# Four modulation products moved from the first layer's attention heads to the second layer's

### Which function is being tuned?

```python
def modulation(cond, w_ada, b_ada):
    mod = jnp.dot(jax.nn.silu(cond), w_ada) + b_ada
    return jnp.split(mod, 6, axis=-1)
...
    h = rms_norm(x, lp['norm1_g']) * (1 + scale) + shift      # shift1, scale1
...
def finish_layer(x, o_mla, o_conv, o_na, gate1, shift2, scale2, gate2, lp):
    mix = jnp.concatenate([o_mla..., o_conv, o_na...], axis=-1)
    x = x + gate1 * jnp.dot(mix, lp['w_out'])
    h = rms_norm(x, lp['norm2_g']) * (1 + scale2) + shift2
    return x + gate2 * grouped_moe(h, ...)
...
        sh1, sc1, g1, sh2, sc2, g2 = modulation(c_ctx, w_ada[l], b_ada[l])   # and the same with c for the latents
```

### Which lines change?

The last four pairs (those of layer 1 with scale2 and gate2) move from turns 7 to 10 of the first layer's heads to turns 2, 4, 6 and 8 of the second layer's. In that layer the rows are turned at turn 10 instead of turn 3, and the bias and the gain that come before are made in turn 9. The store of keys is issued ahead of the rows' store in that layer. The staging place of the rows is a part of `xn` instead of `biased`, so that a wait of VectorE at score group 8 falls away. The second layer keeps eight rotating banks until its group opens, then seven.

```diff
+LAST_TURNS, ROWS_TURN = (2, 4, 6, 8), (3, 10)
+OWN_PAIRS = len(LATER_PAIRS) - len(LAST_TURNS)
+OWN_ROWS = 6 - len(LAST_TURNS) // 2
 def pairs_after(n, what, i=0):
     if n:
-        return []
+        return [LATER_PAIRS[OWN_PAIRS + LAST_TURNS.index(i)]] if what == "turn" and i in LAST_TURNS else []
...
-    return LATER_PAIRS[first:first + count]
+    return LATER_PAIRS[:OWN_PAIRS][first:first + count]
...
         if i == 3:
-            order += heads_transposed(1) + [("rows",)]
+            order += heads_transposed(1)
+        if i == ROWS_TURN[n]:
+            order += [("rows",)]
...
-        around, i = BANKS - 1 if n == 0 else BANKS, 0
+        kept, i = n == 0, 0
         for key in psum_plan(n):
             if key[0] == "group":
-                b = BANKS - 1
+                b, kept = BANKS - 1, True
             else:
-                b, i = i % around, i + 1
+                b = i % (BANKS - kept)
+                i = b + 1
...
-        mod_rows = biased[0:4 * 2 * KC, 0, 0, 0:P]
+        mod_rows = xn[0:4 * 2 * KC, 2, HEADS * VD + NAH * NAD:HEADS * VD + NAH * NAD + P]
...
                     modulation(l, pairs_after(n, "turn", i))
-                close_modulation(l)
+                    if not pairs_after(n, "turn", i):
+                        close_modulation(l)
...
-                        if (g, t) == (8, 1):
-                            dve.wait_ge(sems["rows_stored"], nth(l, "rows_stored", 16))
...
-                    if i == 2:
+                    if i == ROWS_TURN[n] - 1:
                         if n == 0:
                             dve.wait_ge(*once_read(l, ("turn", LATER_PAIRS.index((0, PAIRS - 1)) // GROUP)))
-                            ada_bias(l, 0, 2, 2)
+                            ada_bias(0, 2, 6)
                             dve.wait_ge(mods_made, 2)
+                        else:
+                            dve.wait_ge(*once_read(l, ("turn", len(LATER_PAIRS) // GROUP - 1)))
+                            ada_bias(n, OWN_ROWS, 6)
+                            dve.wait_ge(mods_made, 4)
                         gain(l, modT[:, n, 4, :, :], V_N2, 4, 2)
...
                 if n == 0:
-                    dve.wait_ge(*once_read(l, ("turn", len(LATER_PAIRS) // GROUP - 1)))
-                    for m in range(1, DEPTH):
-                        ada_bias(l, m, 0, 2)
-                    dve.wait_ge(mods_made, DEPTH + 1)
+                    dve.wait_ge(*once_read(l, ("turn", OWN_PAIRS // GROUP - 1)))
+                    ada_bias(1, 0, OWN_ROWS)
+                    dve.wait_ge(mods_made, 3)
```

More of the change, by code:

```diff
@@ L238, in psum_plan @@
         pairs(pairs_after(n, "turn", i))
-    order += [("turn", p) for p in open_group]
+        if not pairs_after(n, "turn", i):
+            order += [("turn", p) for p in open_group]
+            open_group.clear()
     order += [("out", 0, 0), ("mix", 3), ("mix", 4), ("out", 1, 0), ("shift",)]
@@ L753, in _, with store_keys @@
                     .then_inc(sems["na_cache_loaded"], 16)
+                def store_keys():
+                    pool.wait_ge(sems["heads_normed"], nth(l, "heads_normed", 3))
+                    pool.dma_start(new_nak[n].rearrange("p (h n) -> p h n", h=NAH), qk[:, 3, :, 0:NAD]) \
+                        .then_inc(sems["keys_stored"], 16)
+                    root(l, "conv", TILES)
+                if n:
+                    store_keys()
                 pool.wait_ge(*once_read(l, ("rows",)))
@@ L760, in _ @@
                 pool.dma_start(G, mod_dram[n][0].partition_broadcast(P)).then_inc(sems["gate1_loaded"], 16)
[L761 to L764, removed]
+                if n == 0:
+                    store_keys()
                 pool.wait_ge(*once_full(l, ("O", len(GROUPS) - 1)))
@@ L2110, in _, with ada_bias @@
                 .then_inc(cond_ready, 1)
[L2111 to L2115, removed]
+            def ada_bias(n, lo, hi):
+                out = modT[:, n, lo:hi, :, :]
+                bias_ = vecs[:, n, V_ADA + lo * KC:V_ADA + hi * KC].rearrange("p (m c) -> p m c", c=KC)
                 dve.tensor_tensor(out, out, middle(bias_, 2), ALU.add) \
@@ L2133, in _ @@
                     dve.wait_ge(*once_read(l, ("mod", *FIRST_PAIRS[-1])))
-                    ada_bias(l, 0, 2, 1)
+                    ada_bias(0, 0, 2)
                     dve.wait_ge(mods_made, 1)
```

### What does the profiler show before the change?

One profiled execution on the slowest core, in us unless ns is written; L12 is line 12 of the kernel. 1 busy time (PEld: TensorE's weight loads), 2 busy tenths in 40 slices (PEclk: granted clock), 3 DMA queues, 4 the chain that ended last, 5 costly groups with the idle time before them and its releaser, 6 DMA issues.

```text
span 1145.4 us, 14964 instructions
## 1 busy us (share of the span) xinstructions
PE 1085.2 (95%) x5668; PEld 864.1 (75%) x5668; DVE 881.7 (77%) x1077; ACT 701.5 (61%) x921; POOL 228.2 (20%) x213
## 2 busy tenths in 40 slices
PE   5899899999899999999999999889899999999996
PEld 2677556688778888888878877678878888888884
DVE  1368555674699999899975888865679999899894
ACT  2334265543487788888855357661278788887880
POOL 2201312011232221222101042211205121221100
PEclk9999899998999999999999998979899999999998
DMA  9866688845589999999952332113599999999971
GB/s 379 337 259 265 239 340 309 324 186 202 234 334 359 370 382 390 366 388 383 397 237 60 129 126 64 48 66 139 207 342 370 357 389 381 369 373 376 373 294 56
DMA packets 54298, 320.66 MB, mean 280 GB/s; under 512 B 11626, under 2 KB 11738, under 8 KB 19280
## 3 DMA queue, kind: packets, MB, share of 16 engines
q1 hardware_dynamic: 38448, 276.59, 62.6%
q0 software_dynamic: 15776, 43.08, 10.1%
HBM read 313.40 MB, written 25.44 MB: 296 GB/s over the span
## 4 chain that ended last, share of the span: by engine, by line
PE 75%; DVE 14%; DMA 3%; ACT 3%; issue 2%; POOL 1%; SPq 0%; DVEq 0%; POOLq 0%; ACTq 0%
PE bank L1272 40%; PE bank L901 6%; DVE w_lo L2427 5%; PE bank L1172 5%; PE bank L919 4%; PE bank L884 3%; DMA ring<-wring_dram 3%; PE bank L1031 3%; PE bank L962 2%; PE bank L996 2%; PE bank L1264 2%; PE bank L891 2%; PE bank L1208 1%; PE bank L929 1%; PE bank L1345 1%
## 5 line engine op out<-in xcount | busy, mean ns | idle before, releaser
L2427 DVE TENSOR_TENSOR w_lo<-ring,w_hi 128x2048 fp32r<-128x2048 f32 x192 | 436.4, 2288 | 42.7 <-ACT w_hi L1703 42.6
L1703 ACT CAST w_hi<-ring 128x2048 fp32r<-128x2048 f32 x192 | 367.2, 1917 | 35.2 <-PE bank L1272 34.8
L1272 PE MATMUL bank<-w_hi,hgT_hi 128*128 128x512 f32 x512 | 203.9, 398 | 6.5 <-issue 4.6
L1272 PE MATMUL bank<-w_hi,hgT_lo 128*128 128x512 f32 x512 | 200.9, 392 | 0.0
L1272 PE MATMUL bank<-w_lo,hgT_hi 128*128 128x512 f32 x512 | 200.8, 392 | 0.0
L812 POOL DMA_INDIRECT y_rows<-y,y_at x26 | 48.2, 1854 | 352.8 <-ACT y L1734 332.5
L1272 PEld LDWEIGHTS bank<-w_hi,hgT_hi 128*128 128x128 f32 x512 | 96.9, 189 | 27.4 <-issue 8.1
L1272 PEld LDWEIGHTS bank<-w_hi,hgT_lo 128*128 128x128 f32 x512 | 96.9, 189 | 20.5
L1272 PEld LDWEIGHTS bank<-w_lo,hgT_hi 128*128 128x128 f32 x512 | 97.1, 190 | 19.3
L1272 PE MATMUL bank<-w_hi,hidT_hi 128*128 128x512 f32 x256 | 102.3, 400 | 0.0
L1272 PE MATMUL bank<-w_hi,hidT_lo 128*128 128x512 f32 x256 | 100.2, 391 | 0.0
(11 more groups left out here) (303 smaller groups left out, 1817.8 us busy)
## 6 DMA issues: line engine op xcount, KB each, us to landing
ring<-wring_dram SPq DMA_DIRECT2D x258, 1024.0 KB, 8.2
y_rows<-hg POOLq DMA_DIRECT2D x6, 1024.0 KB, 6.2
kT<-mod_dram POOLq DMA_DIRECT2D x4, 1024.0 KB, 8.6
late<-y_rows POOLq DMA_DIRECT2D x4, 1024.0 KB, 14.6
ring<-wring_dram SPq DMA_DIRECT2D x4, 832.0 KB, 10.4
h_rows<-h_tok POOLq DMA_DIRECT2D x6, 512.0 KB, 2.9
ring<-wring_dram SPq DMA_DIRECT2D x4, 640.0 KB, 10.7
bias<-na_bias_dram POOLq DMA_DIRECT2D x32, 64.0 KB, 6.6
```

The lines of the kernel that those rows point to most:

```text
L1272: mm = pe.matmul(b[:, :], a, w[m], start=(start and k == 0), stop=(stop and k == 2))
L1703: act.copy(w_hi[:, q, :], in_ring(l, expert_slot(e, i))).then_inc(hi_made[q], 1)
L2427: dve.tensor_tensor(w_lo[:, q, :], in_ring(l, expert_slot(e, i)), w_hi[:, q, :], ALU.subtract) \
```

### What were the times without the change?

| | us |
|---|---|
| median of three runs | 1150.25 (1146.23 to 1150.77) |
| the profiled execution, its time | 1147.22 |
| its span in the profile | 1145.4 |
| TensorE busy | 1085.2 (95%) |
| VectorE busy | 881.7 (77%) |
| ScalarE busy | 701.5 (61%) |
| GpSimd busy | 228.2 (20%) |
| share of the chain that ended last: TensorE, VectorE, DMA, ScalarE | 75%, 14%, 3%, 3% |
| first layer's heads and start of the output projection, from about | 140 to 241 |
| second layer's, from about | 653 to 776 |

### Did it help?

The edit cost 0.85% of the run time.

The changed kernel took 1159.93 us (median of 4 runs, 1157.48 to 1160.59) against 1149.6 us for the kernel before, run beside it. The ratio is 1.0085 with a 95% interval of 1.0057 to 1.0112: 0.85% slower, some 10 us. The profiled execution took 1160.59 us with a span of 1158.8 us.

A forecast was written before the change was run, and what follows sets the result against it. It took TensorE and, where that idles, short VectorE and ScalarE chains as the bound. The first layer's -3.7 us and the second's 8.5 to 12 gave +4.8 to +8; it took +5: 1155 us, 8 in 10 between 1146 and 1163.

The forecast's parts named there:

- a sum that reached +8: Whole kernel: the first layer's -3.7 us plus the second layer's 8.5 to 12 us, from +4.8 to +8 us; +5 taken.
- Turn 9: the statistics begin 3 to 5 us later, because the copy comes only behind the split of w_out.: Second layer's heads, turn 9: VectorE waits for the turned group's copy, so the convolution statistics start 3 to 5 us later.
- The pairs of turns 4 and 8 cost 1.85 us each, that of turn 6 nothing.: Second layer's heads: turns 4 and 8 cost 1.85 us each; turn 6 falls before a VectorE chain with idle TensorE.
- The pair of turn 2 costs 1.85 to 3.6 us.: Second layer's heads, turn 2: the pair lands where six matmuls take 3.09 instead of 1.57 us, costing 1.85 to 3.6.
- the way to the other side: Second layer: pairs fill idle time and lift slow stretches, saving some 8 us, about 1144 us; over 0.5% faster given 0.14.
- The sum in the second layer is 8.5 to 12 us.: Second layer's heads: the pairs of turns 2, 4, 6, 8 and turn 9's later statistics together cost 8.5 to 12 us.
- The first layer gives 3.7 us back, and nothing from the pairs of turns 9 and 10, which run beside the chain.: First layer's heads: pairs of turns 7 and 8 are on the chain, 3.7 us; behind them VectorE's convolution statistics carry it.
- The smaller load on the DMA queue buys nothing.: First layer's heads: the smaller DMA load gains nothing, as no load is on the chain there.

### Why was the prediction right in direction and place, and wrong in a step?

The forecast was 1155 us, between 1146 and 1163, as a cost in the second layer's heads less a smaller gain in the first layer's. The kernel took 1159.93 us against 1149.6. The direction and the place of the cost were right; the forecast rise of 5 us was half of the measured one. It was taken at the low end of a sum that reached +8, because the added work might keep TensorE's clock up.

**The main cause.** The time was lost in the second layer's heads, which took 136.55 instead of 125.72 us, and the first layer's heads gave nothing back for it. The largest piece stands in the second layer's turn 9. There VectorE waits 3.91 us for the last group's copy, which stands behind a 1.91 us split in ScalarE's program, before it makes the convolution statistics that everything behind needs. They start 4.4 us later for it, TensorE's idle time there grows from 3.09 to 7.46 us, and its low clock lasts longer. Putting the statistics ahead of this wait, in the changed kernel and with nothing else altered, brought these heads from 136.55 to 132.95 us; as the same program took 135.4 us in two other profiles, the wait is worth 2.4 to 3.6 us. VectorE still stood 1.65 us for the same copy. The second part is the pairs' own TensorE time: 2.0 us of empty matmuls in each of their four places, added to the kernel before, lengthened the same stretch by 2.5 us (3.1 us by turn 9, some of it regained behind). The medians of whole executions point the same way, but are too wide apart to size these pieces.

- *Turn 9: the statistics begin 3 to 5 us later, because the copy comes only behind the split of w_out.* Right, by 4.4 us, and for this reason. The Trainium skill says in "PSUM — Partial Sum Buffer", section "Engine vs sequencer instructions", that ScalarE's, VectorE's and GpSimd's queues are strict first in, first out. The trace agrees: the turned group was complete by 749.27 us and was copied from 751.49 on, right behind the split of 1.91 us that began at 749.69.
- *The pairs of turns 4 and 8 cost 1.85 us each, that of turn 6 nothing.* Right: +1.7 and +1.9 us, and +0.3.
- *The pair of turn 2 costs 1.85 to 3.6 us.* Wrong. It lay in a stretch where six matmuls took 3.30 instead of 1.78 us because the clock was low (0.58 from 698 to 706 us). With the pair the clock stayed at 1.00 from 700 to 710 us, as it did with empty matmuls of 2.0 us in its place, so that by the scores of turn 4 the layer was 0.45 us ahead. The forecast had named this as the way to the other side, and it worked only here.
- *The sum in the second layer is 8.5 to 12 us.* It was 10.8, but two terms stood in for others, and that the sum came out is in part luck: turn 2 gave time back, the pairs had cost 3.4 us by turn 9, the wait is worth at most 3.6, and some 4 us arose that were not in the sum. They hold the 1.65 us and the copying that remain with the statistics ahead, the group's eight small matmuls (0.96 us), and the eighth bank that the open group takes: with seven banks in place of eight and nothing else altered in the kernel before, about 1.0 us arose between turns 9 and 11, which is within what two profiles of one program differ. These pieces were not separated further; what each weighs is open.
- *The first layer gives 3.7 us back, and nothing from the pairs of turns 9 and 10, which run beside the chain.* The failed step is to put these two pairs at nothing. It accounts for 4.0 us in these heads, of which the experts behind gave 1.5 us back; what else was missing from the forecast came from the pieces of the point above. The 3.7 us came, 3.85 us by turn 9. But the pairs of turns 9 and 10 were not idle ballast: without them TensorE fell to the lower of its two clocks (a granted clock of 0.63 from the scores of turn 10 to the output projection, against 1.00 before), 14 matmuls took 2.88 instead of 1.51 us, and the heads took 108.58 against 108.27 us. With eight empty matmuls in the place of each of these two pairs they took 104.47 us at a clock of 1.00, the whole 3.8 us. The whole kernel shows little of it: its median was 1158.06 us, a ratio of 1.0094 to the kernel before, in part because the experts behind took 1.6 us more again. On the Trainium skill's "TensorE: Matmul & The Clock Gate", section "What's actually happening", the clock is at one of two levels, 1.2 or 2.4 GHz; the rows agree, as the six score matmuls took 1.78 or 3.35 us and a stretch at the lower level shows 0.50.
- *The smaller load on the DMA queue buys nothing.* Right for these heads: no load is on the chain there. The experts' stretch behind was 1.5 us shorter, because the first expert's 48 matmuls took 11.15 instead of 12.69 us, at a clock of 1.00 instead of 0.75 in their first 6 us. The eight profiles divide by this: in two of them, that of the change and that with the statistics put ahead of the wait, the clock stays up at the first expert and the stretch takes 356.5 us; in the other six, among them both with empty matmuls in the first layer and the same smaller load, it falls there and the stretch takes 358.0 to 358.5 us. So it goes with when the clock falls and not with the load; what moves the fall was not tried.

### What carries over to other kernels?

Work moved off a full engine may have been what held its clock: before counting a removed filler as free or as a gain, look at the granted clock of the stretch, and at how long the same matmuls take in a stretch that lacks such work. A late producer costs less by its own time than by the first in-order wait put before it: ask what stands behind that wait on the waiting engine, and what stands ahead of the release on the releasing one. An accumulation group held open over several turns also takes a bank from everything that rotates.

### What did the runs show of the hardware?

- TensorE's clock fell in the first layer of the changed kernel with small gaps only: in the 12.3 us from 204.7 us on it was busy for 11.36, and the gaps shown by the trace there were 0.27 and 0.59 us. At 216 us the scores already ran slow. The kernel with the statistics put ahead of the wait, which has the same first layer's matmuls, shows the same fall; in the six profiles with pairs or empty matmuls in this place the clock stayed at 1.00.
- Empty matmuls of 128 columns in 32-bit floats show in the trace as two each: 16 show as 32 and took 3.74 us, 8 show as 16 and took 2.00. Filler has to be measured before it stands for something else.
- Added TensorE work cost far less than its length in these heads, where TensorE waits now and then: four sets of 2.0 us cost 2.5 us of the stretch, four of 3.8 to 5.0 us cost 7.8. Part of this is the clock: the mean granted one over the stretch rose from 0.92 to 0.95 and 0.94.
